# A 32-channel product unit spread over four column groups of the array, with one folding product

## The edit

The 16 products of unit 2 no longer all write partitions 0 to 31 of the bank. Product k writes the 32 partitions of column group k % 4, so that four partial sums of 32 channels lie under one another in one bank. ScalarE copies the whole bank to SBUF, and one product with a 128 by 32 folding matrix (four identity matrices of 32 stacked, made by one VectorE reduction of the identity matrix) adds the four partial sums back into partitions 0 to 31 of the same bank. The folding product stands in TensorE's program after three steps of the next unit; from there ScalarE evicts the unit as before.

```diff
         if u == 2:
-            mm = pe.matmul(bank[0:32, :], self.narrow[:, k, :], u_T[:, k, :], start=(k == 0), stop=(k == KD - 1))
+            quarter = k % 4
+            mm = pe.matmul(bank[32 * quarter:32 * quarter + 32, :], self.narrow[:, k, :], u_T[:, k, :], start=(k < 4), stop=(k >= KD - 4))
...
+        fold = W[:, 0:32]
+        quarters = tmp
...
-                dense.fill(pe, u_T, 6 * KD)
+                dense.fill(pe, u_T, 3 * KD + 3)
+                wait("masks", 2)
+                wait("quarters_kept", 1)
+                pe.matmul(dense.bank[0][0:32, :], fold, quarters, start=True, stop=True).then_inc(sem["quarters_summed"], 1)
+                dense.fill(pe, u_T, 3 * KD - 3)
                 lora_w(0)
...
+                    elif kind == "rank" and j == 0:
+                        done(act.activation(G_in[0][:, 1:1 + T], bank[:, :], ACT.Copy))
                     elif kind == "rank":
-                        n = (P, 32)[j]
-                        done(act.activation(G_in[j][0:n, 1:1 + T], bank[0:n, :], ACT.Copy))
+                        act.activation(quarters, bank[:, :], ACT.Copy).then_inc(sem["quarters_kept"], 1)
+                        wait("quarters_summed", 1)
+                        done(act.activation(G_in[1][0:32, 1:1 + T], bank[0:32, :], ACT.Copy))
...
+                    step.did(dve.tensor_reduce(fold, ident[:, :].rearrange("p (q n) -> p n q", n=32), AX.X, ALU.add))
+                    step.wait()
                     dve.memset(carry, 1.0).then_inc(sem["masks"], 1)
```

More of the change, by code:

```diff
@@ L491, in stream_one @@
         R = bank[2:8]
-        names = ["settled", "counted", "mask_step", "masks", "cleared", "rows_in", "change", "mixed", "ranks",
+        fold = W[:, 0:32]
+        quarters = tmp
+        names = ["quarters_kept", "quarters_summed", "settled", "counted", "mask_step", "masks", "cleared", "rows_in", "change", "mixed", "ranks",
                  "lora_w", "lora_a", "lora_g", "key_sum", "bonus_sum", "sig", "gate_ev", "keys", "keys_sq", "keys_root", "logs", "exps",
```

## The computation

```python
u = rms_norm(h, norm_mix[l])
proj = u @ w_in[l]                      # 512 x 2048 times 2048 x 5408
...
proj = proj + (prev_frame(proj) - proj) * mu
r, k, v, wd, ad, gd = split(proj)       # gd: the last 160 columns
g = jax.nn.sigmoid(gd) @ g_up
...
return (y * g.astype(f32)).astype(proj.dtype)
```

## Baseline

| | us |
|---|---|
| median of 3 executions | 3876.73 |
| lowest, highest | 3876.51, 3877.37 |
| the profiled execution, its own time | 3875.67 |
| its span in the profile | 3873.9 |
| TensorE matmul busy in the span | 3567.3 (92%) |
| TensorE weight load busy | 2123.0 (55%) |
| VectorE busy | 1263.4 (33%) |
| ScalarE busy | 539.1 (14%) |

### Profiler output for the unedited kernel

The page is one execution under the profiler, slowest core; times in us unless marked ns, Lnnn a source line. Parts: engine busy times, 40 slices in busy tenths (PEclk is TensorE's granted clock), DMA queues, the critical chain, the costliest instruction groups (busy, mean ns, idle before and its releaser), DMA issues. The chain is left out here.

```text
span 3873.9 us, 48151 instructions
## 1 busy us (share of the span) xinstructions
PE 3567.3 (92%) x20413; PEld 2123.0 (55%) x20413; DVE 1263.4 (33%) x2316; ACT 539.1 (14%) x978; POOL 419.0 (11%) x404
## 2 busy tenths in 40 slices
PE   8999999999899887777777759999999999999999
PEld 4455555555545433223232218654446888888888
DVE  2226555557411200000000014427202355454442
ACT  2122212222201100000000004110011010332000
POOL 0000000000000000000000000003110000465511
PEclk9999999999899899999999989999999999999999
DMA  4211112111151699999999987323453322222432
GB/s 117 65 46 45 46 46 64 50 46 37 52 185 47 259 421 422 422 422 422 420 421 418 419 334 170 94 82 95 101 122 101 114 87 76 77 82 101 158 117 77
DMA packets 318685, 666.31 MB, mean 172 GB/s; under 512 B 42972, under 2 KB 227718, under 8 KB 265125
## 3 DMA queue, kind: packets, MB, share of 16 engines
q1 hardware_dynamic: 310693, 636.35, 45.3%
q0 software_dynamic: 7808, 27.28, 2.0%
HBM read 636.44 MB, written 43.91 MB: 176 GB/s over the span
## 5 line engine op out<-in xcount | busy, mean ns | idle before, releaser
L1873 PE MATMUL experts_run_bank<-whole_big 128*64 128x512 f32 x2048 | 490.5, 626 | 170.0 <-DMA whole_big<-in_expert_w_gate 100.5
L2396 PE MATMUL stream_bank<-whole_big 128*128 128x256 f32 x2912 | 638.4, 380 | 0.6 <-DVE whole_big L3498 0.6
L255 PE MATMUL first_bank<-whole_big 128*128 128x512 f32 x1344 | 631.5, 608 | 1.3 <-PEq L80 1.3
L2396 PEld LDWEIGHTS stream_bank<-whole_big 128*128 128x128 f32 x2912 | 551.6, 190 | 80.0 <-issue 3.7
L2301 PE MATMUL stream_bank<-whole_big 128*128 128x512 f32 x1024 | 443.9, 593 | 0.0
L1873 PEld LDWEIGHTS experts_run_bank<-whole_big 128*64 128x64 f32 x2048 | 170.4, 143 | 489.3 <-issue 489.0
L255 PEld LDWEIGHTS first_bank<-whole_big 128*128 128x128 f32 x1344 | 241.5, 190 | 267.3 <-issue 257.4
L2301 PEld LDWEIGHTS stream_bank<-whole_big 128*128 128x128 f32 x1024 | 193.0, 190 | 236.4 <-issue 235.9
L1893 PE MATMUL experts_run_bank<-whole_big 128*64 128x512 f32 x1024 | 230.0, 596 | 35.0 <-DMA whole_big<-in_expert_w_down 22.6
L1938 DVE TENSOR_TENSOR whole_big<-whole_big,experts_run_bank 128x512 f32<-128x512 f32 x16 | 11.0, 687 | 650.4 <-PE experts_run_bank L1873 650.4
L2447 DVE TENSOR_TENSOR whole_big<-stream_bank,whole_big 128x256 f32<-128x256 f32 x250 | 102.1, 421 | 329.4 <-PE stream_bank L2396 329.3
(11 more groups left out here) (465 smaller groups left out, 3177.0 us busy)
## 6 DMA issues: line engine op xcount, KB each, us to landing
whole_big<-in_expert_w_gate SPq DMA_DIRECT2D x128, 1024.0 KB, 27.1
whole_big<-in_expert_w_up SPq DMA_DIRECT2D x128, 1024.0 KB, 30.0
whole_big<-in_expert_w_down SPq DMA_DIRECT2D x128, 1024.0 KB, 26.9
whole_big<-in_w_in SPq DMA_DIRECT2D x110, 1024.0 KB, 7.8
whole_big<-in_w_out SPq DMA_DIRECT2D x16, 1024.0 KB, 7.3
whole_big<-in_w_out SPq DMA_DIRECT2D x8, 2048.0 KB, 12.7
gates_two<-whole_big SPq DMA_DIRECT2D x40, 256.0 KB, 7.8
whole_big<-gates_two POOLq DMA_DIRECT2D x40, 256.0 KB, 3.0
```

Of the source, the lines that this page charges most:

```text
L255: mm = pe.matmul(bank[:, :], slot[:, k, sub * P:(sub + 1) * P], u_T[:, k, :], start=(k == 0), stop=(k == KD - 1))
L1873: mm = pe.matmul(bank[self.half(h), :], self.x_T[:, PARTS * q + k, self.half(h)], self.ring[slot][:, k, :], start=(q == 0 and k == 0), sto ...
L2396: mm = pe.matmul(self.place[m % 3], weights[:, k, :], left[:, k, :], start=(k == 0), stop=(k == self.k - 1))
```

## Measured

The kernel needs nearly the same time, 0.29% less.

| | before | after |
|---|---|---|
| median, us | 3878.98 (9 runs) | 3867.62 (9 runs) |
| lowest to highest, us | 3876.51 to 3884.23 | 3865.74 to 3873.19 |
| the profiled execution, its time, us | 3875.67 | 3873.19 |
| its span, us | 3873.9 | 3871.5 |

The ratio is 0.9971, 95% interval 0.9961 to 0.9981: the kernel became 11.4 us (0.29%) faster. The profiled execution of the changed kernel is the slowest of its nine, so the two spans differ by only 2.4 us; stretches inside them are compared, not the spans.

What follows compares the result with a forecast made beforehand. The prediction took TensorE as the bound and summed -6.9 us (overlap of two passes), +0.86 us (folding product) and +0.3 us (shape changes) to -5.7 us, giving 3871.0 us, range 3866.5 to 3874.5 us.

Steps and rivals of the forecast that it cites:

- TensorE bounds this stretch and hands the saving on: Around and behind the 32-channel unit TensorE is always busy, so its saving moves all later work forward, nearly whole.
- the cost of the folding: At the unit, the added folding product costs 0.86 us for two passes, two more array shape changes 0.3 us.
- ScalarE's extra copy: The added copy before the folding product, 0.60 us, hides behind three steps of the next unit, 2.6 us.
- how far the groups overlap: In the 32-channel unit, in-order issue lets two passes run at a time: 6.9 us, 6.9 us less than before.
- The prediction's rival: Four groups overlap fully in the unit, paced by 0.11 us weight loads: 3.5 to 4 us; chance one in five.
- the outcome over 0.2% faster: The whole kernel becomes faster by over 0.2%; given probability 0.20, against 0.78 for within 0.2%.

Runs made afterwards that it cites:

- the second comparison: The changed kernel, unaltered, run again on one chip beside the kernel before (median 3880.10 us): 3868.44 us (8 runs), ratio 0.9973 (0.9962 to 0.9983).

## Afterwards

### Why the prediction was half right

**The cause of the measured gain is the overlap of four column groups.** With the unit's 16 products dealt to four groups in turn, its 32 passes (two for each float32 product) took 3.57 us instead of 13.85. With the same program but all products in one group (and the copy and the fold over the 32 rows in use) they took 13.84 us again, and the kernel took 3879.18 us, no faster than the 3880.10 us of the kernel before beside it. The steps between scale as well: from one group, to blocks of four products for each group, to the groups in turn, the stretch up to the first later low rank product was 56.41, 51.36 and 46.14 us, and the kernel took 3879.18, 3874.97 and 3868.44 us, that is 5.1 and 10.3 us less in the stretch and 4.2 and 10.7 us less at the end.

**Right: TensorE bounds this stretch and hands the saving on.** The prediction read this from an engine that is busy all the way behind the unit. The changed kernel is as full (868.25 us busy from 100 to 980 us, against 868.30), and what the stretch gains arrives at the end within the scatter. From the first later low rank product to the first product of the experts it was 1197.5 us in the profile of the kernel before and 1195.5 to 1199.0 us in six profiles of the changed kernel and its variants.

**Right: the cost of the folding.** It was put at 0.86 us for two passes and, without a row for it, 0.3 us for the two changes of array shape, 1.16 us. The trace has 1.17 us for all that was added, so 0.31 us for the changes of shape; the kernel with all products in one group and the same fold has 1.16 us (56.41 us against 55.25). ScalarE's extra copy was hidden behind three steps of the next unit, as said.

**Wrong: how far the groups overlap.** The prediction took as likeliest that the second pass of a product, standing right behind the first in the same column group, holds up the issue, so that only two passes run at a time: 6.9 us for the unit and 5.7 us saved, 3871.0 us. The unit took 3.57 us and the stretch gave 9.11 us; the median was 3867.62 us. This one term was too long by 3.3 us. (By its own rule it is one pass alone, then fifteen pairs, then one alone, so 17 pass lengths or 7.3 us, and not 32 x 0.216 = 6.9.)

The term was drawn from the experts' products, which go to two column groups of 64 in turn and ran two at a time. At first sight that is what an issue that waits gives and also what full overlap of two groups gives. But the two differ at the start of the run, and there the trace of the kernel before already spoke against waiting. Its timeline up to 1320.7 us shows:

```profile
1320.52 0.23 PEld L1873 LDWEIGHTS experts_run_bank<-whole_big 128*64 128x64 f32 x4 [1.19 <-issue]
1320.55 0.65 PE L1873 MATMUL experts_run_bank<-whole_big 128*64 128x512 f32 x2 [0.98 <-DVE whole_big L1931]
```

Two passes start together at once, with four weight loads, where a waiting issue would start the first pass alone. Likewise the first 12 passes span 2.79 us: five steps of 0.43 us and one pass's own 0.6 us, where waiting would need six steps, 3.2 us.

What the runs show in its place: a group takes up to four passes, one in work and three behind it, and only a fifth one stops the issue. With products dealt in turn each group gets two passes in a row, and nothing stops. With runs of three and of four products to a group, six and eight passes in a row, the unit took 6.22 and 8.79 us, the 14 and 20 pass lengths that this limit gives; with runs of two, four passes in a row, 3.60 us, the 8 pass lengths of products dealt in turn. The 6.22 us had been forecast from this limit before that kernel was built.

**The prediction's rival had the size, by a wrong reason.** The prediction gave one chance in five to full overlap, with 3.5 to 4 us for the unit, 8.7 to 9.2 us saved and 3867.8 us. Unit and saving in the stretch (3.57 and 9.11 us) came so; the outcome over 0.2% faster was rated too low, and the measured time lay inside the stated range because that range also took in this rival. That 3867.62 us is so near 3867.8 is in part luck: the forecast counted from 3876.73 us, the median of three executions, and over nine the kernel before had 3878.98 us, so the measured difference is 11.4 us, twice the 5.7 forecast and 2.3 us more than the stretch gives. The reason was wrong too: it held that 32 weight loads of 0.11 us one after the other would set the pace. They don't: loads for four groups stand within 0.13 us, and what sets the pace is a round of four passes every 0.43 us, 8 x 0.43 = 3.4 us. The Trainium skill says in "TensorEngine Tiling (Array Packing)", Key Properties, that different tiles can do their weight loads and matmuls in parallel. The trace agrees, with four loads in 0.13 us.

**Open.** The stretch explains 9.1 us, 0.23%, of a measured 0.29% with an interval from 0.19% to 0.39%; the second comparison had 0.27% (0.17% to 0.38%). The point values leave 2 to 3 us over. By the medians, the kernel with two neighbouring products to each group came out 13.6 us below the one before, 4.5 us more than its stretch gives (9.07 us), and the kernel with all products in one group and the fold 0.9 us below it, where its stretch says 1.2 us above. Executions of one kernel spread over 4 to 9 us, and the profiled ones differ ahead of the unit. Its start lies at 67.79 us before and 70.32 us after, but also at 68.21 us in the kernel with two neighbouring products to each group and at 71.06 us in a later profile of the changed kernel, whose openings have the same instructions as the changed kernel's. The 64 passes just ahead of the unit took 29.40 us before, 29.39 after and 27.70 us where the unit starts at 68.21, with a granted clock from 40 to 50 us of 0.87, 0.83 and 1.00. No run here tells whether anything of those 2 to 3 us is real.

### What to carry to other kernels

Here a product with 32 output channels cost as much as one with 128 (0.435 and 0.432 us a pass). Spreading its contraction over column groups and adding the partial sums with one small product divided its time by 3.9 for four groups, at 1.2 us for the adding. Deal the products out in turn or in twos: the same instructions in runs of four to a group took 8.8 us instead of 3.6. Before reading a limit from a trace, write down how the row would look under each theory, its first and last moments included. Two groups running two at a time fitted two theories in the steady state; the start of the same run told them apart.

### What the runs showed of the hardware

- In these runs each column group took four passes (two float32 products), one in work and three behind it, and the issue went on to other groups meanwhile. For 32 passes, runs of 2, 4, 6 and 8 to a group took 3.57, 3.60, 6.22 and 8.79 us, which are 8, 8, 14 and 20 pass lengths and the changes of shape; a single waiting list shared by the groups gives these counts at no length. A later pass of another group so starts ahead of an earlier one: with four products to each group the second group began at 72.58 us, four pass lengths after the unit's start at 70.84, when the first still had four of its eight passes to run. The Trainium skill says in "TensorE: Matmul & The Clock Gate", The mechanism, that matmuls start strictly in program order. These runs differ from it in starts across column groups, and the measurement decides; four groups also started their passes together, at a pass length of 0.43 us as with one group, so the four streams of 512 float32 columns from the same 128 partitions did not slow one another.
- A change of the array's shape cost about 0.15 us: the folding product adds two changes and 1.17 us, of which two passes in a run are 0.86 us, and 0.31 us is left. The page on tiling of the Trainium skill, "TensorEngine Tiling (Array Packing)", says in Key Properties that a change of mode drains the engine. The trace agrees in that time is lost at each change; it does not show what the engine does in it.
